# The last down block and the final norm made in two token halves

## The chip, the cores and the metric

The kernel runs on all 8 cores of one Trainium2 chip. Each core computes its own share of the tokens and never waits for another core. The time is device microseconds of the slowest core. Before the change three runs took 386.14, 386.19 and 386.55 us, so the median is 386.19 us.

## The reference, cut to what matters

One layer of a streaming encoder: a combined projection, two attention branches, a gated merge, a SwiGLU block and a final norm. All of it is float32. The part that the change touches is the end:

```python
def merge_and_ffn(x, ya, yb, ga, gb, w_oa, w_ob, w_out, g_ffn, w_gu, w_down):
    ...
    x = x + jnp.einsum('btd,de->bte', merged, w_out)
    h = rmsnorm(x, g_ffn)
    a, u = jnp.split(jnp.einsum('btd,df->btf', h, w_gu), 2, axis=-1)
    return x + jnp.einsum('btf,fd->btd', jax.nn.silu(a) * u, w_down)
...
y_prompt = rmsnorm(xp, g_final)     # x * rsqrt(mean(x*x over 1024 features) + eps) * g_final
y_sample = rmsnorm(xs, g_final)
```

The model width is 1024, the inner width 2816. There are 1024 prompt frames and 64 sample frames.

## The kernel before, in words

Each core owns 128 prompt frames and 8 sample frames, 136 tokens (`OWN`). From the attention on, everything is done for these 136 tokens alone. Activations lie with features on the 128 partitions and tokens along the free axis, so a tile `[128, 8, 136]` holds all 1024 features of the core's tokens. Weights are the stationary operand of TensorE and come in chunks of eight 128x128 blocks (512 KB) through a ring of 13 slots, loaded by SyncE's queue; tokens are the moving operand. A float32 product of the program appears in the trace as two passes, each a weight load (LDWEIGHTS) and a MATMUL.

The order of the work is written out by hand. The list `DENSE` names every accumulation group, the PSUM bank that it uses and which engine empties it; `EVENT` gives the value of the semaphore `pe_dense` at which a group is finished. The engines' programs are plain loops with semaphore waits.

The end of the program, in the order of the work:

- TensorE makes eight down blocks (L869). Block j gives output features 128j to 128j+127 for all 136 tokens: 22 products over the inner width, 44 passes.
- VectorE adds the residual to each finished block (L1519, `x2`, shown as `x` in the trace) and multiplies it by the norm's gain into `y_sb` (L1521).
- ScalarE squares each block of `x2` (L1141, `sq1`, shown as `sq`). GpSimd adds up the squares of blocks 0 to 6 in `sq_total` (L523).
- TensorE sums the squares over the partitions by multiplying with a matrix of ones: once for `sq_total` (L850) and once for the squares of block 7 (L852), in `mean_square(1)`, which comes behind the last down block.
- ScalarE takes the square root (L1128), VectorE the reciprocal (L1495), then VectorE multiplies `y_sb` by it in two instructions, features 0 to 511 and 512 to 1023 (L1527).
- SyncE sends each half of the features to memory as soon as it is there (L469) and waits for both transfers (L474). The program ends with that.

So everything behind the last down block is a chain through five engines in which one waits for the other.

Of the kernel before, what the change touches and what calls it, by code (L numbers as in the profile page):

```python
# [8 lines left out]
ALU = mybir.AluOpType  # L9
ACT = mybir.ActivationFunctionType  # L10
AX_X = mybir.AxisListType.X

NCORES = 8
P = 128
D = 1024
KD = D // P
# [5 lines left out]
NFF = FF // P  # L22
# [7 lines left out]
OWN_P = SEQ // NCORES  # L30
OWN_S = DEC // NCORES
OWN = OWN_P + OWN_S
OWN0 = SEQ - OWN_P
SAMPLE0 = SEQ
TC = SAMPLE0 + DEC
# [33 lines left out]
CH = {name: i for i, name in enumerate(CHUNKS)}  # L69
# [5 lines left out]
RAW_SLOT = [i % RING if i < WIDE_FROM else (RING + i - WIDE_FROM) % WIDE_RING for i in range(N_CHUNKS)]  # L75
# [24 lines left out]
DENSE = []  # L100
# [29 lines left out]
for _j in range(NFF):  # L130
    DENSE.append((("gu", _j, 0), (1 + 2 * _j) % 8, "dve"))
    DENSE.append((("gu", _j, 1), (2 + 2 * _j) % 8, "dve"))
    if _j == 0:
        DENSE.append((("norm", 0), 0, "act"))
for _j in range(KD):
    DENSE.append((("down", _j), (1 + _j) % 8, "sum"))
DENSE.append((("norm", 1), 1, "act"))

GROUP_AT = {g[0]: n for n, g in enumerate(DENSE)}
EMPTIED = []  # L140
# [10 lines left out]
EVENT, CHUNK_EVENT = {}, {}  # L151
# [29 lines left out]
        LOW_COUNT[_i] = len(LOW_COUNT) + 1  # L181


N_UNITS = 2 + HEADS
NEW_BANKS = [4, 5, 1, 2]
PV_BANK = [6, 7, 6, 7, 6, 6, 6, 6]
# [13 lines left out]
PAR = dict(g_mix=0, g_ffn=8, g_final=16, b_q=24, b_gate=32, b_ka=48, b_va=49, b_kb=50, sinks=55, sink_rows=63)  # L200
# [3 lines left out]
def build_program():  # L204
    nc = bass.Bass("TRN2", target_bir_lowering=False)
# [32 lines left out]
    with ExitStack() as ctx:  # L238
        cursor = [(nc.sbuf_base + 63) // 64 * 64]

        def place(name, shape, dt=F32, at=None):
            n = 4
            for s in shape[1:]:
                n *= s
            off = cursor[0] if at is None else at
            if at is None:
                cursor[0] += (n + 31) // 32 * 32
                assert cursor[0] <= nc.sbuf_usable_end, (name, cursor[0])
            else:
                assert off + n <= nc.sbuf_usable_end, name  # L250
            return nc.alloc_sbuf_tensor_at(name, shape, dt, offset=off)
# [3 lines left out]
        w_raw = place("w_raw", [P, WIDE_RING, 1024], at=W0)  # L255
# [8 lines left out]
        ones = place("ones", [P, P])  # L264
        par = place("par", [P, N_PAR])
        eps = place("eps", [P, 1])
# [49 lines left out]
        act = place("act", [P, NFF, OWN], at=KV0)  # L316
# [28 lines left out]
        x1 = place("x1", [P, KD, OWN])  # L345
        assert cursor[0] <= H1
        cursor[0] = H1
        PR0 = H0
# [4 lines left out]
        sq1 = place("sq1", [P, KD, OWN], at=PR0 + 4 * KD * OWN + 16 * OWN)  # L353
        rms = place("rms", [P, 2, OWN], at=PR0 + 8 * KD * OWN + 16 * OWN)
# [1 line left out]
        silu_in = place("silu_in", [P, 2, OWN], at=PR0 + 8 * KD * OWN + 32 * OWN)  # L356
        up = place("up", [P, 2, OWN], at=PR0 + 8 * KD * OWN + 40 * OWN)
        x2 = place("x2", [P, KD, OWN], at=PR0 + 8 * KD * OWN + 48 * OWN)
        y_sb = place("y_sb", [P, KD, OWN], at=PR0)
        sq_total = place("sq_total", [P, OWN], at=PR0 + 12 * KD * OWN + 48 * OWN)  # L360
        root_warm = place("root_warm", [P, 1], at=PR0 + 12 * KD * OWN + 52 * OWN)
        assert 12 * KD * OWN + 52 * OWN + 4 <= 8192 * 3
        ps = ctx.enter_context(nc.psum_tensor("ps", [P, 8, 512], F32))
# [21 lines left out]
        pe_dense, cache_used, cached_ready = new_sem("pe_dense"), new_sem("cache_used"), new_sem("cached_ready")  # L385
        x1_ready = new_sem("x1_ready")
        emptied = {"act": new_sem("emptied_act"), "gate": new_sem("emptied_gate"), "dve": new_sem("emptied_dve"), "sum": x1_ready}
# [13 lines left out]
        sq1_ready, sq_added = new_sem("sq1_ready"), new_sem("sq_added")  # L401
# [3 lines left out]
        def k8(t, slot):  # L405
            return t[:, slot, :].rearrange("p (k n) -> p k n", k=8)

        def landed_at(i):
            return landed[RAW_SLOT[i]], 16 * SLOT_USE[i]
# [37 lines left out]
        @block.sync  # L447
        def _(sp):
            sp.dma_start(par[:, :], par_d).then_inc(par_landed, 16)
            sp.dma_start(x_first[:, :, :], xown_d.rearrange("p (k n) -> p k n", k=KD)).then_inc(own_landed, 16)  # L450
            for i in range(N_CHUNKS):
                if SLOT_HELD[i] is not None:
                    sp.wait_ge(*raw_free(SLOT_HELD[i]))
                    if CHUNKS[SLOT_HELD[i]][0] == "x":
                        sp.wait_ge(squared, CHUNKS[SLOT_HELD[i]][1] + 3)
                elif i >= WIDE_FROM:

                    sp.wait_ge(pe_dense, EVENT[LAST_BEFORE])
                src = x_d[CHUNKS[i][1]] if CHUNKS[i][0] == "x" else wts_d[i]
                sp.dma_start(w_raw[:, RAW_SLOT[i], :], src).then_inc(landed[RAW_SLOT[i]], 16)  # L460
                if i == CH["vb", 1]:
                    sp.dma_start(x_smp[:, :, :], xsmp_d.rearrange("p (k n) -> p k n", k=KD)).then_inc(smp_landed, 16)
                if i == CH["x", 2]:
                    sp.dma_start(consts[:, :], const_d).then_inc(const_landed, 16)
            for half in range(2):

                sp.wait_ge(y_ready, half + 1)
                n = KD * OWN // 2
                sp.dma_start(y_d[:, n * half:n * half + n],  # L469
                             y_sb[:, 4 * half:4 * half + 4, :].rearrange("p k n -> p (k n)")).then_inc(y_stored, 16)  # L470

            sp.wait_ge(lf_stored, 16 * 2)
            sp.wait_ge(stored, 16 * 10)
            sp.wait_ge(y_stored, 16 * 2)  # L474
# [52 lines left out]
        def _(pe):  # L527
            def bank_free(n):

                if BEFORE[n] is not None:  # L530
                    eng, count = EMPTIED[BEFORE[n]]
                    pe.wait_ge(emptied[eng], count)
# [312 lines left out]
            def mean_square(x):  # L845

                n = GROUP_AT["norm", x]
                bank_free(n)
                pe.wait_ge(sq_added, (KD - 2) * (x + 1))
                nc.tensor.matmul(ps[:, DENSE[n][1], 0:OWN], ones[:, :], sq_total[:, :], start=True, stop=False)  # L850
                pe.wait_ge(sq1_ready, KD * (x + 1))
                nc.tensor.matmul(ps[:, DENSE[n][1], 0:OWN], ones[:, :], sq1[:, KD - 1, :], start=False, stop=True).then_inc(pe_dense, 1)  # L852

            for j in range(NFF):
                for x in range(2):
                    own_block(GROUP_AT["gu", j, x], CH["gu", 2 * j + x], h2, ready=h2_ready if j + x == 0 else None)
                if j == 0:
                    mean_square(0)
            for j in range(KD):
                n = GROUP_AT["down", j]  # L860
                bank_free(n)
                for k in range(NFF):
                    t = j * NFF + k
                    i = CH["down", t // 8]
                    if t % 8 == 0:
                        pe.wait_ge(*landed_at(i))
                    if j == 0:
                        pe.wait_ge(act_ready, k + 1)
                    last = nc.tensor.matmul(ps[:, DENSE[n][1], 0:OWN], k8(w_raw, RAW_SLOT[i])[:, t % 8, :], act[:, k, :], start=k == 0, stop=k == NFF - 1)  # L869
                    if t % 8 == 7 or k == NFF - 1:  # L870
                        last.then_inc(pe_dense, 1)
            mean_square(1)


        @block.scalar
        def _(a):
# [248 lines left out]
            def root_of(x):  # L1125
                n = GROUP_AT["norm", x]
                a.wait_ge(pe_dense, EVENT["norm", x])
                nc.scalar.activation(rms[:, 0, :], ps[:, DENSE[n][1], 0:OWN], ACT.Sqrt, scale=1.0 / D, bias=eps[:, :]).then_inc(emptied["act"], 1)  # L1128

            root_of(0)  # L1130

# [4 lines left out]
                    a.wait_ge(act_ready, j - 1)  # L1136
                nc.scalar.activation(silu_a[:, j % 2, :], silu_in[:, j % 2, :], ACT.Silu).then_inc(silu_ready, 1)  # L1137
            nc.scalar.activation(root_warm[:, :], eps[:, :], ACT.Sqrt)
            for j in range(KD):
                a.wait_ge(x1_ready, KD + j + 1)  # L1140
                nc.scalar.activation(sq1[:, j, :], x2[:, j, :], ACT.Square).then_inc(sq1_ready, 1)  # L1141
            root_of(1)


        @block.vector
        def _(v):
            steps = [0]

            def mark(ins):

                ins.then_inc(step, 1)
                steps[0] += 1

            def settle():

                v.wait_ge(step, steps[0])
# [334 lines left out]
                nc.vector.tensor_scalar(h2[:, j, :], x1[:, j, :], par[:, PAR["g_ffn"] + j:PAR["g_ffn"] + j + 1], None, ALU.mult).then_inc(h2_ready, 1)  # L1491

            def inverse_root(x):
                v.wait_ge(emptied["act"], EMPTIED[GROUP_AT["norm", x]][1])
                mark(nc.vector.reciprocal(rms[:, 1, :], rms[:, 0, :]))  # L1495
                settle()

            inverse_root(0)
# [14 lines left out]
                if j:  # L1513
                    gated(j - 1)
            gated(NFF - 1)
            for j in range(KD):
                n = GROUP_AT["down", j]
                v.wait_ge(pe_dense, EVENT["down", j])
                nc.vector.tensor_tensor(x2[:, j, :], ps[:, DENSE[n][1], 0:OWN], x1[:, j, :], ALU.add).then_inc(x1_ready, 1)  # L1519
                v.wait_ge(x1_ready, KD + j + 1)  # L1520
                scaled_x2 = nc.vector.tensor_scalar(y_sb[:, j, :], x2[:, j, :], par[:, PAR["g_final"] + j:PAR["g_final"] + j + 1], None, ALU.mult)  # L1521
                mark(scaled_x2)
            inverse_root(1)
            settle()
            for half in range(2):
                part = y_sb[:, 4 * half:4 * half + 4, :]
                nc.vector.tensor_tensor(part, part, rms[:, 1, :].unsqueeze(1).broadcast_to([P, 4, OWN]), ALU.mult).then_inc(y_ready, 1)  # L1527

    return nc

# [153 lines left out]
```

## Time and profile before

| what | value |
|---|---|
| median of the three runs | 386.19 us |
| the profiled execution's own time | 385.36 us |
| its span (slowest core, first to last instruction) | 383.8 us |
| spans of the eight cores | 381.9 to 383.8 us |
| granted TensorE clock of the cores | 0.994 to 0.998 |
| TensorE MATMUL busy | 361.6 us, 94% of the span, 3085 passes |
| TensorE weight loads busy | 346.2 us, 90% |
| VectorE / ScalarE / GpSimd busy | 42% / 30% / 5% |

The span counts from the first to the last instruction; the execution's own time has 1.56 us around it. TensorE's busy time is the time in which at least one pass is under way: passes overlap, so the mean duration of one pass (279 ns) is much longer than the distance between two of them.

### The profile page before, as it was taken

What the parts mean: (1) busy time and instruction counts of PE and PEld (TensorE: products, weight loads), DVE (VectorE), ACT (ScalarE), POOL (GpSimd) and SP (SyncE); (2) the same over time, 40 slices, a digit from 0 to 9 for tenths busy, and PEclk for the clock granted to TensorE, in tenths of its full rate; (3) what the DMA queues carried; (4) which work ended last, traced back from release to release, by engine and by line L of the source; (5) the groups of instructions that cost most, each with busy time, mean ns of one, the idle gap of its engine ahead of it and who ended that gap; (6) DMA issues with size and microseconds to landing.
All of it is one profiled execution on the core that took longest, in us unless ns stands there. A gap on an engine that the chain in (4) does not pass through costs nothing.

```text
span 383.8 us, 8398 instructions; the slowest of 8 cores (381.9 to 383.8 us)
## 1 busy us (share of the span) xinstructions
PE 361.6 (94%) x3085; PEld 346.2 (90%) x3085; DVE 162.4 (42%) x406; ACT 116.3 (30%) x286; POOL 18.3 (5%) x38
## 2 busy tenths in 40 slices
PE   0599999999999999999989999999999999999993
PEld 0599999999999999966778899999999999999993
DVE  3879999403319884433451224313212212111113
ACT  2968730245330416433534330113000000110000
POOL 0110000000100001510000000110000000000000
PEclk9999999999999999999999999999999999999998
DMA  6968131289400000999994399999999888999101
GB/s 166 257 221 283 57 110 55 76 281 271 144 0 2 0 2 5 290 332 304 341 325 166 131 263 333 343 338 340 301 323 281 275 297 277 287 281 295 50 2 58
DMA packets 22040, 78.34 MB, mean 204 GB/s; under 512 B 2856, under 2 KB 2984, under 8 KB 21864
## 3 DMA queue, kind: packets, MB, share of 16 engines
q1 hardware_dynamic: 20880, 74.46, 61.0%
q0 software_dynamic: 1120, 3.34, 3.3%
q8 instruction: 26, 0.43, 0.5%
q14 instruction: 14, 0.11, 0.1%
HBM read 76.18 MB, written 1.61 MB: 203 GB/s over the span
## 4 chain that ended last, share of the span: by engine, by line
PE 92%; DMA 2%; ACT 2%; DVE 2%; issue 1%; DVEq 0%; ACTq 0%; POOLq 0%
PE ps L552 40%; PE ps L869 11%; PE ps L539 10%; PE ps L541 9%; PE ps L540 9%; PE ps L690 2%; PE ps L659 2%; PE ps L718 2%; DMA wf_raw<-w_forget 2%; PE ps L766 1%; PE ps L825 1%; PE ps L712 1%; ACT h_hi L932 1%; PE ps L617 1%; PE ps L806 1%
## 5 line engine op out<-in xcount | busy, mean ns | idle before, releaser
L552 PE MATMUL ps<-h,w_raw 128*128 128x136 f32 x704 | 81.9, 279 | 0.0
L552 PEld LDWEIGHTS ps<-h,w_raw 128*128 128x128 f32 x704 | 81.7, 190 | 0.0
L539 PE MATMUL ps<-w_hi,h_hi 128*128 128x264 f32 (+3 forms) x144 | 42.7, 297 | 13.6 <-DVE w_lo L1160 13.6
L552 PE MATMUL ps<-h_own,w_raw 128*128 128x136 f32 x384 | 47.1, 281 | 0.1
L552 PEld LDWEIGHTS ps<-h_own,w_raw 128*128 128x128 f32 x384 | 45.3, 190 | 1.4 <-issue 1.2
L541 PE MATMUL ps<-w_hi,h_lo 128*128 128x264 f32 (+3 forms) x144 | 41.8, 290 | 0.0
L540 PE MATMUL ps<-w_lo,h_hi 128*128 128x264 f32 (+3 forms) x144 | 41.7, 290 | 0.0
L869 PE MATMUL ps<-act,w_raw 128*128 128x136 f32 x352 | 40.9, 279 | 0.0
L869 PEld LDWEIGHTS ps<-act,w_raw 128*128 128x128 f32 x352 | 40.8, 190 | 0.0
L539 PEld LDWEIGHTS ps<-w_hi,h_hi 128*128 128x128 f32 (+1 forms) x144 | 27.4, 190 | 13.6 <-issue 13.6
L539 PE MATMUL ps<-h_hi,w_hi 128*128 128x384 f32 (+1 forms) x112 | 36.7, 328 | 0.0
L541 PE MATMUL ps<-h_hi,w_lo 128*128 128x384 f32 (+1 forms) x112 | 36.4, 325 | 0.0
L540 PE MATMUL ps<-h_lo,w_hi 128*128 128x384 f32 (+1 forms) x112 | 36.4, 325 | 0.0
L540 PEld LDWEIGHTS ps<-w_lo,h_hi 128*128 128x128 f32 (+1 forms) x144 | 27.4, 190 | 0.0
L541 PEld LDWEIGHTS ps<-w_hi,h_lo 128*128 128x128 f32 (+1 forms) x144 | 27.4, 190 | 0.0
L1137 ACT ACTIVATE silu_a<-silu_in 128x136 f32<-128x136 f32 x22 | 6.9, 316 | 65.3 <-DVE silu_in L1512 65.3
L1160 DVE TENSOR_TENSOR w_lo<-w_raw,w_hi 128x1024 fp32r<-128x1024 f32 x10 | 12.0, 1223 | 23.4 <-ACT w_hi L884 23.4
L539 PEld LDWEIGHTS ps<-h_hi,w_hi 128*128 128x128 f32 x112 | 21.0, 188 | 0.5 <-issue 0.3
L540 PEld LDWEIGHTS ps<-h_lo,w_hi 128*128 128x128 f32 x112 | 21.0, 188 | 0.0
L541 PEld LDWEIGHTS ps<-h_hi,w_lo 128*128 128x128 f32 x112 | 21.0, 188 | 0.0
L1512 DVE TENSOR_TENSOR up<-ps,rms 128x136 f32<-128x136 f32 x22 | 6.6, 299 | 32.5 <-PE ps L552 32.4
L932 ACT ACTIVATE h_hi<-w_raw,par 128x128 fp32r<-128x128 f32 x56 | 17.1, 393 | 0.0
(244 smaller groups left out, 441.5 us busy)
## 6 DMA issues: line engine op xcount, KB each, us to landing
w_raw<-weights SPq DMA_DIRECT2D x132, 512.0 KB, 6.6
w_raw<-x_tiles SPq DMA_DIRECT2D x7, 512.0 KB, 6.1
window_bias_sb<-window_bias POOLq DMA_DIRECT2D x1, 1024.0 KB, 7.0
x_first<-x_own SPq DMA_DIRECT2D x1, 544.0 KB, 6.9
x_own_sb<-x_own POOLq DMA_DIRECT2D x1, 544.0 KB, 11.2
y<-y_sb SPq DMA_DIRECT2D x2, 272.0 KB, 2.1
bv_rows<-b_values POOLq DMA_DIRECT2D x1, 260.0 KB, 8.0
x_smp<-x_sample_rows SPq DMA_DIRECT2D x1, 256.0 KB, 9.1
```

Of the source, the lines that this page charges most:

```text
L539: nc.tensor.matmul(out, l_hi, r_hi, start=start, stop=False)
L540: nc.tensor.matmul(out, l_hi, r_lo, start=False, stop=False)
L541: return nc.tensor.matmul(out, l_lo, r_hi, start=False, stop=stop)
L552: last = nc.tensor.matmul(ps[:, DENSE[n][1], 0:OWN] if out is None else out, w[:, k, :], x[:, y, 0:OWN], start=y == 0, stop=y == len(kts) - 1)
L659: nc.tensor.matmul(ps[:, 2 * e + c, :], qb[rows, p, :], k_t[rows, p, cols], start=True, stop=False)
L690: last = nc.tensor.transpose(ps[:, 4 + half, P * x:P * x + P], src, ident)
L718: last = nc.tensor.matmul(ps[rows, PV_BANK[v], 0:P], v_tok[:, kt, dims], src[:, 256 * kt + P * e:256 * kt + P * e + P], start=kt == 0, sto ...
L869: last = nc.tensor.matmul(ps[:, DENSE[n][1], 0:OWN], k8(w_raw, RAW_SLOT[i])[:, t % 8, :], act[:, k, :], start=k == 0, stop=k == NFF - 1)
L932: nc.scalar.activation(h_hi[:, k, c0:c0 + w], src[:, k, 0:w], ACT.Copy, scale=par[:, PAR["g_mix"] + k:PAR["g_mix"] + k + 1]).then_inc(h_hi ...
L1137: nc.scalar.activation(silu_a[:, j % 2, :], silu_in[:, j % 2, :], ACT.Silu).then_inc(silu_ready, 1)
L1160: nc.vector.tensor_tensor(half_of(w_lo, i), raw_part(i), half_of(w_hi, i).bitcast(F32), ALU.subtract).then_inc(lo_done, 1)
L1512: nc.vector.tensor_tensor(dst[:, j % 2, :], ps[:, DENSE[n][1], 0:OWN], rms[:, 1, :], ALU.mult).then_inc(emptied["dve"], 1)
```

## The change

The last of the eight down blocks is made twice with half of the tokens each: tokens 0 to 67 and tokens 68 to 135 (`HALF` = 68). The final norm, the multiplication and the output go by these token halves as well. `y_sb` is laid out half by half, so that each half is one piece in memory. The products of the first half's norm stand within the second half's products, ahead of its thirteenth (`NORM_AT` = 12).

```diff
-for _j in range(KD):
-    DENSE.append((("down", _j), (1 + _j) % 8, "sum"))
-DENSE.append((("norm", 1), 1, "act"))
+for _j in range(KD - 1):
+    DENSE.append((("down", _j), 1 + _j, "sum"))
+DENSE += [(("last", 0), 0, "sum"), (("norm", 1), 2, "act"), (("last", 1), 1, "sum"), (("norm", 2), 3, "act")]
...
-        y_sb = place("y_sb", [P, KD, OWN], at=PR0)
+        y_sb = place("y_sb", [P, 2, KD, HALF], at=PR0)
...
             def mean_square(x):
 
                 n = GROUP_AT["norm", x]
+                cols = slice(HALF * (x - 1), HALF * x) if x else slice(0, OWN)
+                out = ps[:, DENSE[n][1], 0:HALF if x else OWN]
                 bank_free(n)
-                pe.wait_ge(sq_added, (KD - 2) * (x + 1))
-                nc.tensor.matmul(ps[:, DENSE[n][1], 0:OWN], ones[:, :], sq_total[:, :], start=True, stop=False)
-                pe.wait_ge(sq1_ready, KD * (x + 1))
-                nc.tensor.matmul(ps[:, DENSE[n][1], 0:OWN], ones[:, :], sq1[:, KD - 1, :], start=False, stop=True).then_inc(pe_dense, 1)
+                pe.wait_ge(sq_added, (KD - 2) * (2 if x else 1))
+                nc.tensor.matmul(out, ones[:, :], sq_total[:, cols], start=True, stop=False)
+                pe.wait_ge(sq1_ready, 2 * KD + x - 1 if x else KD)
+                nc.tensor.matmul(out, ones[:, :], sq1[:, KD - 1, cols], start=False, stop=True).then_inc(pe_dense, 1)
...
-            for j in range(KD):
+            for j in range(KD - 1):
                 n = GROUP_AT["down", j]
...
-            mean_square(1)
+            for h in range(2):
+                n = GROUP_AT["last", h]
+                bank_free(n)
+                for k in range(NFF):
+                    t = (KD - 1) * NFF + k
+                    i = CH["down", t // 8]
+                    if t % 8 == 0 and h == 0:
+                        pe.wait_ge(*landed_at(i))
+                    if h and k == NORM_AT:
+                        mean_square(1)
+                    last = nc.tensor.matmul(ps[:, DENSE[n][1], 0:HALF], k8(w_raw, RAW_SLOT[i])[:, t % 8, :], act[:, k, HALF * h:HALF * h + HALF], start=k == 0, stop=k == NFF - 1)
+                last.then_inc(pe_dense, 1)
+            mean_square(2)
...
-            for j in range(KD):
+            for j in range(KD - 1):
                 a.wait_ge(x1_ready, KD + j + 1)
                 nc.scalar.activation(sq1[:, j, :], x2[:, j, :], ACT.Square).then_inc(sq1_ready, 1)
-            root_of(1)
+            for h in range(2):
+                cols = slice(HALF * h, HALF * h + HALF)
+                a.wait_ge(x1_ready, 2 * KD + h)
+                nc.scalar.activation(sq1[:, KD - 1, cols], x2[:, KD - 1, cols], ACT.Square).then_inc(sq1_ready, 1)
+                root_of(1 + h)
...
-            inverse_root(1)
-            settle()
-            for half in range(2):
-                part = y_sb[:, 4 * half:4 * half + 4, :]
-                nc.vector.tensor_tensor(part, part, rms[:, 1, :].unsqueeze(1).broadcast_to([P, 4, OWN]), ALU.mult).then_inc(y_ready, 1)
...
+            for j in range(KD - 1):
+                residual(j, GROUP_AT["down", j], slice(0, OWN), OWN, y_sb[:, :, j, :], KD + j + 1)
+            for h in range(2):
+                cols = slice(HALF * h, HALF * h + HALF)
+                residual(KD - 1, GROUP_AT["last", h], cols, HALF, y_sb[:, h, KD - 1, :], 2 * KD + h)
+                inverse_root(1 + h)
+                settle()
+                nc.vector.tensor_tensor(y_sb[:, h, :, :], y_sb[:, h, :, :], rms[:, 1, cols].unsqueeze(1).broadcast_to([P, KD, HALF]), ALU.mult).then_inc(y_ready, 1)
```

`residual` does for a block, or for a half of the last one, what the loop on L1519 and L1521 did. SyncE sends `y_sb[:, half, :, :]`, the same number of bytes as before, and the host puts the halves back in order.

TensorE's end of program before, from the last down block's second chunk on; in brackets the semaphores that a row waits for, `sq_119` is `sq1`:

```order
L869 MATMUL ps<-act,w_raw 128x136 [waits landed8]
L869 MATMUL ps<-act,w_raw 128x136 x7
L869 MATMUL ps<-act,w_raw 128x136 [waits landed9]
L869 MATMUL ps<-act,w_raw 128x136 x7
L850 MATMUL ps<-sq_total,ones 128x136 [waits x1_ready,sq_added]
L852 MATMUL ps<-sq_119,ones 128x136 [waits sq1_ready]
```

The same place after the change (line numbers are those of the changed kernel):

```order
L886 MATMUL ps<-act,w_raw 128x68 [waits landed8]
L886 MATMUL ps<-act,w_raw 128x68 x7
L886 MATMUL ps<-act,w_raw 128x68 [waits landed9]
L886 MATMUL ps<-act,w_raw 128x68 x7
L886 MATMUL ps<-act,w_raw 128x68 [waits x1_ready]
L886 MATMUL ps<-act,w_raw 128x68 x11
L854 MATMUL ps<-sq_total,ones 128x68 [waits x1_ready,sq_added]
L856 MATMUL ps<-sq_119,ones 128x68 [waits sq1_ready]
L886 MATMUL ps<-act,w_raw 128x68 x10
L854 MATMUL ps<-sq_total,ones 128x68 [waits x1_ready,sq_added]
L856 MATMUL ps<-sq_119,ones 128x68 [waits sq1_ready]
```

The block's 22 products of 136 columns became 44 of 68 columns, and the first half's two norm products stand between the second half's twelfth and thirteenth.

VectorE's end of program before, from the seventh down block on (`x_124` is `x2`, `x_115` is `x1`):

```order
L1519 TENSOR_TENSOR x_124<-ps,x_115 128x136 [waits pe_dense]
L1521 TENSOR_SCALAR y_sb<-x_124,par 128x136 [waits x1_ready]
L1519 TENSOR_TENSOR x_124<-ps,x_115 128x136 [waits pe_dense]
L1521 TENSOR_SCALAR y_sb<-x_124,par 128x136 [waits x1_ready]
L1495 RECIPROCAL rms<-rms 128x136 [waits emptied_act]
L1527 TENSOR_TENSOR y_sb<-y_sb,rms 128x544 [waits dve_step]
L1527 TENSOR_TENSOR y_sb<-y_sb,rms 128x544
```

The same place after the change:

```order
L1541 TENSOR_TENSOR x_124<-ps,x_115 128x136 [waits pe_dense]
L1544 TENSOR_SCALAR y_sb<-x_124,par 128x2x68 [waits x1_ready]
L1541 TENSOR_TENSOR x_124<-ps,x_115 128x68 [waits pe_dense]
L1544 TENSOR_SCALAR y_sb<-x_124,par 128x68 [waits x1_ready]
L1517 RECIPROCAL rms<-rms 128x68 [waits emptied_act]
L1553 TENSOR_TENSOR y_sb<-y_sb,rms 128x544 [waits dve_step]
L1541 TENSOR_TENSOR x_124<-ps,x_115 128x68 [waits pe_dense]
L1544 TENSOR_SCALAR y_sb<-x_124,par 128x68 [waits x1_ready]
L1517 RECIPROCAL rms<-rms 128x68 [waits emptied_act]
L1553 TENSOR_TENSOR y_sb<-y_sb,rms 128x544 [waits dve_step]
```

One reciprocal of 136 became two of 68, and of the two multiplications one now stands ahead of the second half's residual sum.

## Rows read from the trace of the kernel before

**Rows 1.** The page: granted TensorE clock in 40 slices; chain's shares by line.

```profile
PEclk9999999999999999999999999999999999999998
...
PE ps L552 40%; PE ps L869 11%; PE ps L539 10%; PE ps L541 9%; PE ps L540 9%; PE ps L690 2%; PE ps L659 2%; PE ps L718 2%; DMA wf_raw<-w_forget 2%; PE ps L766 1%; PE ps L825 1%; PE ps L712 1%; ACT h_hi L932 1%; PE ps L617 1%; PE ps L806 1%
```

**Rows 2.** The page, costliest groups: line, shapes, count | busy us, mean ns | idle.

```profile
L869 PE MATMUL ps<-act,w_raw 128*128 128x136 f32 x352 | 40.9, 279 | 0.0
```

**Rows 3.** Timeline from 376.5 us: start us, duration us, instruction, [idle before <-releaser].

```profile
376.28 0.51 PE L869 MATMUL ps<-act,w_raw 128*128 128x136 f32 x3
...
376.63 0.40 PE L850 MATMUL ps<-sq_total,ones 128*128 128x136 f32 x2
376.90 0.30 DVE L1519 TENSOR_TENSOR x<-ps,x 128x136 f32<-128x136 f32 x1 [4.40 <-PE ps L869]
377.29 0.32 ACT L1141 ACTIVATE sq<-x 128x136 f32<-128x136 f32 x1 [4.78 <-DVE x L1519]
...
377.75 0.47 PE L852 MATMUL ps<-sq,ones 128*128 128x136 f32 x2 [0.73 <-ACT sq L1141]
378.32 0.37 ACT L1128 ACTIVATE rms<-ps,eps 128x136 f32<-128x136 f32 x1 [0.71 <-PE ps L852]
378.80 1.00 DVE L1495 RECIPROCAL rms<-rms 128x136 f32<-128x136 f32 x1 [1.20 <-ACT rms L1128]
379.97 1.36 DVE L1527 TENSOR_TENSOR y_sb<-y_sb,rms 128x544 f32<-128x544 f32 x2 [0.17 <-DVE rms L1495]
380.77 0.98 SPq L469 DMA_DIRECT2D y<-y_sb  x2
```

**Rows 4.** The page, DMA issues: count, KB each, median us to landing.

```profile
y<-y_sb SPq DMA_DIRECT2D x2, 272.0 KB, 2.1
```

**Rows 5.** Timeline of TensorE from 330 us, the down products.

```profile
335.86 40.94 PE L869 MATMUL ps<-act,w_raw 128*128 128x136 f32 x352
```

**Rows 6.** Timeline of TensorE at 90.68 us, products that move 128 columns.

```profile
90.68 1.95 PE L617 MATMUL ps<-consts_sb,inv_tok 128*128 128x128 f32 x16
```

**Rows 7.** Timeline of TensorE at 219 us, a product that moves 64 columns.

```profile
219.10 0.33 PE L816 MATMUL ps<-pa_new_t,vc_a 128*128 128x64 f32 x2
```

**Rows 8.** Line L816's instructions: duration ns min/median/max, first and last start us.

```profile
L816 PE MATMUL ps<-pa_new_t,vc_a x2: 219/247/275, 219.1 to 219.2; 128*128 128x64 f32 x2
```

**Rows 9.** Timeline of TensorE at 22 us, a product that moves one column.

```profile
22.10 0.28 PE L541 MATMUL ps<-w_hi,h_lo 128*64 128x264 f32 x1
22.22 0.28 PE L575 MATMUL ps<-ones,own_sum 128*128 128x1 f32 x2
```

**Rows 10.** Line L575's instructions: duration ns min/median/max, first and last start us.

```profile
L575 PE MATMUL ps<-ones,own_sum x2: 166/208/250, 22.2 to 22.2; 128*128 128x1 f32 x2
```

**Rows 11.** Timeline of the weight loads (PEld) at 22 us.

```profile
22.10 0.31 PEld L575 LDWEIGHTS ps<-ones,own_sum 128*128 128x128 f32 x2
22.33 0.19 PEld L539 LDWEIGHTS ps<-w_hi,h_hi 128*128 128x128 f32 x1
22.44 0.19 PEld L540 LDWEIGHTS ps<-w_lo,h_hi 128*128 128x128 f32 x1
```

**Rows 12.** Groups by line and shape, VectorE and ScalarE at other widths.

```profile
L1174 DVE TENSOR_TENSOR own_sum<-sq 128x136 f32<-128x136 f32 x1 | 0.3, 301 | 0.5 <-DVE sq L1169 0.5
L1174 DVE TENSOR_TENSOR tile_sum<-sq 128x64 f32<-128x64 f32 x1 | 0.2, 225 | 0.1
L1190 DVE RECIPROCAL inv_tok<-root_tok 128x1 f32<-128x1 f32 x8 | 1.3, 158 | 1.5 <-ACT root_tok L938 1.4
L938 ACT ACTIVATE root_tok<-ps,eps 128x1 f32<-128x1 f32 x8 | 2.1, 260 | 21.6 <-PE ps L575 21.6
L911 ACT ACTIVATE sq<-x_smp 128x512 f32<-128x512 f32 x1 | 0.6, 615 | 0.0
```

**Rows 13.** Stretches around the end: length, busy PE, PEld, DVE, ACT, POOL (instructions), PEclk, DMA.

```profile
378.22:380.95 2.73, 0.00 (x1) 0.00 (x0) 1.98 (x3) 0.37 (x1) 0.00 (x0) 1.00 0.00 0
380.95:383.80 2.85, 0.00 (x0) 0.00 (x0) 0.38 (x1) 0.00 (x0) 0.00 (x0) 0.50 0.50 196
```

More of the change, by code:

```diff
@@ L32 @@
 OWN = OWN_P + OWN_S
+HALF = OWN // 2
 OWN0 = SEQ - OWN_P
@@ L181 @@
         LOW_COUNT[_i] = len(LOW_COUNT) + 1
+NORM_AT = 12
 N_UNITS = 2 + HEADS
@@ L469, in _ @@
                 sp.dma_start(y_d[:, n * half:n * half + n],
-                             y_sb[:, 4 * half:4 * half + 4, :].rearrange("p k n -> p (k n)")).then_inc(y_stored, 16)
+                             y_sb[:, half, :, :].rearrange("p k n -> p (k n)")).then_inc(y_stored, 16)
             sp.wait_ge(lf_stored, 16 * 2)
@@ L1127, in root_of @@
                 a.wait_ge(pe_dense, EVENT["norm", x])
-                nc.scalar.activation(rms[:, 0, :], ps[:, DENSE[n][1], 0:OWN], ACT.Sqrt, scale=1.0 / D, bias=eps[:, :]).then_inc(emptied["act"], 1)
+                cols = slice(HALF * (x - 1), HALF * x) if x else slice(0, OWN)
+                nc.scalar.activation(rms[:, 0, cols], ps[:, DENSE[n][1], 0:HALF if x else OWN], ACT.Sqrt, scale=1.0 / D, bias=eps[:, :]).then_inc(emptied["act"], 1)
             root_of(0)
@@ L1493, in inverse_root @@
             def inverse_root(x):
+                cols = slice(HALF * (x - 1), HALF * x) if x else slice(0, OWN)
                 v.wait_ge(emptied["act"], EMPTIED[GROUP_AT["norm", x]][1])
-                mark(nc.vector.reciprocal(rms[:, 1, :], rms[:, 0, :]))
+                mark(nc.vector.reciprocal(rms[:, 1, cols], rms[:, 0, cols]))
                 settle()
@@ L1515, in _, with residual @@
             gated(NFF - 1)
[L1516 to L1522, printed above, removed]
-            inverse_root(1)
-            settle()
-            for half in range(2):
-                part = y_sb[:, 4 * half:4 * half + 4, :]
-                nc.vector.tensor_tensor(part, part, rms[:, 1, :].unsqueeze(1).broadcast_to([P, 4, OWN]), ALU.mult).then_inc(y_ready, 1)
+            def residual(j, n, cols, width, out, ready):
+                v.wait_ge(pe_dense, EVENT[DENSE[n][0]])
+                nc.vector.tensor_tensor(x2[:, j, cols], ps[:, DENSE[n][1], 0:width], x1[:, j, cols], ALU.add).then_inc(x1_ready, 1)
+                v.wait_ge(x1_ready, ready)
+                src = x2[:, j, cols] if width == HALF else x2[:, j, :].rearrange("p (h n) -> p h n", h=2)
+                mark(nc.vector.tensor_scalar(out, src, par[:, PAR["g_final"] + j:PAR["g_final"] + j + 1], None, ALU.mult))
+            for j in range(KD - 1):
[6 more added lines that the diff above has]
+                nc.vector.tensor_tensor(y_sb[:, h, :, :], y_sb[:, h, :, :], rms[:, 1, cols].unsqueeze(1).broadcast_to([P, KD, HALF]), ALU.mult).then_inc(y_ready, 1)
     return nc
@@ L1666 @@
     r = run_bass_kernel_spmd(_program(), in_maps, core_ids=list(range(NCORES))).results
-    y = [r[c]["y"].reshape(P, KD, OWN).transpose(2, 1, 0).reshape(OWN, D) for c in range(NCORES)]
+    y = [r[c]["y"].reshape(P, 2, KD, HALF).transpose(1, 3, 2, 0).reshape(OWN, D) for c in range(NCORES)]
     kb = [r[c]["kb"].transpose(2, 1, 0).reshape(OWN_P + DEC, 512) for c in range(NCORES)]
```

## The prediction

> **What bounds the kernel now.** I read the page first. TensorE is under way through almost the whole span at the full granted clock, and the chain that ended last runs over its products; the down products alone are 11% of it [rows 1]. They show no idle time before any of their 352 passes [rows 2]: the weights had always landed, so every nanosecond added to a pass of the last block moves the end. Then I read the timeline behind the last product [rows 3]. The last pass begins at 376.28 + 0.51 - 0.28 = 376.51 us. From there one engine waits for the other: residual sum at 376.90, square at 377.29, norm product at 377.75, root at 378.32, reciprocal at 378.80 (1.00 us long), the two multiplications from 379.97 to 381.33, and the second transfer, which needs 2.1 us to land [rows 4]. TensorE has nothing to do there but the norm's four passes, of which the first two (L850, [rows 3]) run under the wait for the square. So the end is a latency chain of some 7 us behind a stage that TensorE bounds. The change shortens the chain's links and pays for it in TensorE's passes. The question is what a pass of half the width costs.
>
> **The price of a half-width pass.** The down products start every (40.94 - 0.28) / 351 = 0.1158 us [rows 2, 5]. Is that the streaming of 136 columns, or the weight load that each pass brings? The trace has narrower passes with a full 128x128 load, which tell the two apart.
> - 128 columns: 16 passes in 1.95 us, the last 0.28 long, so (1.95 - 0.28) / 15 = 0.1115 us [rows 6]. By width alone it would be 0.1158 x 128 / 136 = 0.109.
> - 64 columns: two passes end 0.33 us after the first began [rows 7]; one alone takes 0.219 [rows 8]. So the second came through 0.33 - 0.219 = 0.11 us after the first. By width alone it would be 0.054.
> - one column: the pair takes 0.28 us [rows 9], one alone 0.166 [rows 10], so 0.11 us again. The loads say the same without the modelled ends: the second begins at 22.10 + 0.31 - 0.19 = 22.22, the next at 22.33 and 22.44 [rows 11].
>
> So below about 130 columns a pass doesn't get cheaper: its load of 128x128 float32 takes 0.11 us, hides behind the previous pass while that is at least as long, and is the distance itself where it is shorter. I take 0.1115, the row with the most passes of its kind. The lower bound is 0.109 (the pairs, within their rounding), the upper bound 0.1158, what a full-width pass takes.
>
> **The change part by part.**
> - Last block: 44 passes of 0.1158 = 5.10 us become 88 of 0.1115 = 9.81 us: +4.72. Nothing hides it, since TensorE is what the end waits for.
> - The norm of the first half: two products, four passes, now stand inside the second half: 4 x 0.1115 = +0.45. They wait for the first half's square. Count from the first pass of the second half, T: the last pass of the first half began at T - 0.11 and takes 0.22, VectorE's sum begins 0.11 after its end and takes 0.23, the square begins 0.10 later and takes 0.26, and TensorE is released another 0.11 on, at T + 0.92. The norm stands 24 passes in, at T + 2.68. No wait. The waits on `sq_added` and the banks are for work done microseconds ago.
> - Together the last pass begins 4.72 + 0.45 = 5.17 us later than before.
> - The chain behind it, for 68 columns, by straight lines between the widths that the trace has. The last pass 0.279 to 0.22 (0.219 at 64 columns, [rows 8]): -0.06. Residual sum 0.30 to 0.23 (301 ns at 136, 225 at 64, [rows 12]): -0.07. Square 0.32 to 0.26 (615 ns at 512, [rows 12]): -0.06. Norm product: two loads as before, the last pass shorter: -0.06. Root 0.37 to 0.32 (260 ns at one column, [rows 12]): -0.06. Reciprocal 1.00 to 0.58 (158 ns at one column, [rows 12], so 6.26 ns per column): -0.42. Multiplications: one of 544 elements remains behind the last product instead of two; half of 1.36 [rows 3]: -0.68. Sum: -1.41.
> - The last transfer has the same 272 KB, and its rows in memory are as long as before. Alone on the queue it may land sooner than behind its neighbour, or not; the rows don't tell two such transfers apart, so I take 0 and allow 0.2 each way.
> - Work laid under the second half: VectorE's reciprocal and multiplication of the first half must be out of the way when the second half's sum is due. The first half's last norm pass begins at T + 27 x 0.1115 = T + 3.01; with 0.22 for the pass, 0.10 to the root, 0.32 for it, 0.10 to the reciprocal, 0.58, 0.17 and 0.73 for the multiplication it ends at T + 5.23. The last product begins at T + 47 x 0.1115 = T + 5.24, and its sum would begin 0.33 later, at T + 5.57. So there is 0.34 us to spare. If that is gone, the sum waits by as much. SyncE's first transfer is issued there too and is over before the second is ready.
> - The gain of seven earlier blocks writing `y_sb` in two pieces of 68, and ScalarE's and GpSimd's order: each ends microseconds before it is needed (in block 7's rows the writer runs beside the square, [rows 3]), so nothing, as long as VectorE doesn't take over 0.3 us more for it.
>
> Sum: +5.17 - 1.41 = +3.76 us. The sum is made on the profiled execution, which took 385.36 us: 389.1. The median of the runs stands 0.83 above it, so I put the difference on the median: 386.19 + 3.76 = 389.95, say 390.0 us. With 0.109 per pass it is 92 x 0.109 - 5.10 - 1.41 = +3.5, with 0.1158 it is +4.1; with 0.3 for the chain's lines and the transfer the forecast's own range is 389.4 to 390.7.
>
> **The rivals.**
> - Not slower: the passes go at their width, because the loads are drawn ahead in a long run of equal products, where the trace has only pairs of narrow ones. Then a pass costs 0.1158 / 2 = 0.058, the block's 88 cost the same 5.10 as before, the norm +0.23, and the covered chain is late: it ends at T + 27 x 0.058 + 2.22 = T + 3.79, the sum would be due at T + 47 x 0.058 + 0.33 = T + 3.06, so it waits 0.73. In all +0.23 + 0.73 - 1.41 = -0.45: 385.7 us. It decides as soon as a pass falls under 0.07 us. For it speaks only that no long run of narrow passes is in the trace; against it that the run of 16 passes at 128 columns already takes more than its width, 0.1115 to 0.109 [rows 6]. The Trainium skill ("TensorE: Matmul & The Clock Gate", Back-to-back issue gap) has the start-to-start distance of an isolated product as columns over the clock plus 2.5 ns; for a float32 pass, which the rows show at two cycles a column, that would make 59 ns and this rival's time. The pairs of 64 columns and of one, at 0.11, go against it.
> - In between: loads overlap in part, say 0.085 us a pass. Then 88 x 0.085 - 5.10 = +2.38, norm +0.34, VectorE late by 27 x 0.085 + 2.22 - (47 x 0.085 + 0.33) = 0.19, chain -1.41: +1.50, 387.7 us.
> - Much slower: behind so short a pass a load can't run at all, and load and pass follow each other: 0.1115 + 0.058 = 0.17. Then 88 x 0.17 - 5.10 = +9.86, norm +0.68, chain -1.41: +9.1, 395.3 us. The pair of 64 columns speaks against it: it would have ended 0.17 apart and did 0.11 [rows 7, 8]. A fall of the granted clock in the halves would cost in the same direction; in the trace it came at 380.95, 2.7 us after TensorE had stopped altogether [rows 13], and the halves always have a pass under way.
>
> **How the numbers follow.** A measurement of this kernel can't tell less than about 0.2%, 0.8 us, from no change. The forecast (390.0) gets 0.87, the rival at full width 0.05 (four fifths of it within 0.2%, one fifth faster), the one in between 0.05, the slow one 0.03. The forecast and the last two are slower: 0.95; within 0.2% 0.04; faster 0.01. The range that holds the time 8 times in 10 is the forecast's own, widened a little at both ends for a chain that comes out 0.3 us off: 389.0 to 391.0. To reach the full-width rival it would have to span 5 us for one chance in twenty.
>
> **What would show it.** Right: the passes of the last block 0.11 us apart, its 92 passes some 10.2 us long, weight loads without a gap, the first half's norm products without idle time before them, the reciprocal at 0.55 to 0.6 us, one multiplication behind the last product, and from the last product's start to the end of the span about 5.9 us instead of 7.3. Wrong: passes 0.06 us apart; TensorE idle ahead of the first half's norm; VectorE still multiplying when the last product ends; a last transfer that takes much more or less than 2.1 us.

## The result and the profile after

The changed kernel takes 390.06 us (median of 5 runs) where the kernel before took 386.14 us (5 runs on the same chip): ratio 1.0100, 95% interval 1.0072 to 1.0128. It is 3.9 us slower; 3.76 had been forecast. One of the five runs of the changed kernel took 413.3 us, with two of its cores at a granted clock of 0.92; the ratios here and below leave such runs out, the medians do not, and the other four runs have a median of 389.5 us.

The span of the profiled execution is 387.4 us (its own time 388.98) where it was 383.8 (385.36). TensorE has 48 passes more (3133 for 3085) and is busy 366.9 us instead of 361.6, so TensorE has 5.3 us more to do. The groups from 371 us on, grouped by shape (columns as in [rows 2]), show the last block and what stands behind it:

```profile
L886 PE MATMUL ps<-act,w_raw 128*128 128x68 f32 x88 | 10.1, 274 | 0.0
L886 PEld LDWEIGHTS ps<-act,w_raw 128*128 128x128 f32 x88 | 10.0, 192 | 0.0
L1553 DVE TENSOR_TENSOR y_sb<-y_sb,rms 128x544 f32<-128x544 f32 x2 | 1.5, 726 | 0.3 <-DVE rms L1517 0.3
L1517 DVE RECIPROCAL rms<-rms 128x68 f32<-128x68 f32 x2 | 1.2, 578 | 4.0 <-ACT rms L1145 4.0
L856 PE MATMUL ps<-sq,ones 128*128 128x68 f32 x4 | 0.8, 281 | 0.6 <-ACT sq L1162 0.6
L854 PE MATMUL ps<-sq_total,ones 128*128 128x68 f32 x4 | 0.8, 275 | 0.0
```

A pass of 68 columns is on record for 274 ns, hardly less than the 279 ns of 136 columns [rows 2], and 88 of them hold TensorE for 10.1 us. Idle time before them is 0.0: nothing was waited for. The weight loads (PEld) are busy for 10.0 us of the same stretch, without idle time too. The timeline of TensorE gives their distance (start us, duration us, count):

```profile
371.42 7.70 PE L886 MATMUL ps<-act,w_raw 128*128 128x68 f32 x68
378.96 0.39 PE L854 MATMUL ps<-sq_total,ones 128*128 128x68 f32 x2
379.18 0.39 PE L856 MATMUL ps<-sq,ones 128*128 128x68 f32 x2
379.40 2.40 PE L886 MATMUL ps<-act,w_raw 128*128 128x68 f32 x20
381.64 0.39 PE L854 MATMUL ps<-sq_total,ones 128*128 128x68 f32 x2
```

From 371.42 to 381.64 us there are 68 + 2 + 2 + 20 = 92 passes: 10.22 / 92 = 0.111 us each. The norm of the first half stands among them like any other pass, without a wait. The chain behind the last product, in the timeline of all engines, answers to [rows 3]:

```profile
380.08 0.58 DVE L1517 RECIPROCAL rms<-rms 128x68 f32<-128x68 f32 x1 [2.94 <-ACT rms L1145]
380.83 0.73 DVE L1553 TENSOR_TENSOR y_sb<-y_sb,rms 128x544 f32<-128x544 f32 x1 [0.17 <-DVE rms L1517]
...
381.64 3.82 SPq L471 DMA_DIRECT2D y<-y_sb  x2
...
381.91 0.23 DVE L1541 TENSOR_TENSOR x<-ps,x 128x68 f32<-128x68 f32 x1 [0.34 <-PE ps L886]
382.23 0.26 ACT L1162 ACTIVATE sq<-x 128x68 f32<-128x68 f32 x1 [2.25 <-DVE x L1541]
...
382.63 0.41 PE L856 MATMUL ps<-sq,ones 128*128 128x68 f32 x2 [0.61 <-ACT sq L1162]
383.14 0.32 ACT L1145 ACTIVATE rms<-ps,eps 128x68 f32<-128x68 f32 x1 [0.65 <-PE ps L856]
383.56 0.58 DVE L1517 RECIPROCAL rms<-rms 128x68 f32<-128x68 f32 x1 [1.06 <-ACT rms L1145]
384.31 0.73 DVE L1553 TENSOR_TENSOR y_sb<-y_sb,rms 128x544 f32<-128x544 f32 x1 [0.17 <-DVE rms L1517]
```

The last product's record begins at 379.40 + 2.40 - 0.27 = 381.53 us. From there to the end of the span it is 5.87 us, where it was 7.3. So the chain did get shorter by the 1.4 us that had been forecast, and the last block, with the first half's norm in it, got longer by 5.1.

### The profile page after: what moved, and what is told of

It reads as the page before. It is cut to its first block, busy times and chain, and to the rows that moved or that the text cites. A ratio compares the mean times of both kernels' runs of the same rounds, so it can differ in the third digit from the quotient of the medians.

```text
span 387.4 us, 8510 instructions; the slowest of 8 cores (385.2 to 387.4 us)
## 1 busy us (share of the span) xinstructions
PE 366.9 (95%) x3133; PEld 351.4 (91%) x3133; DVE 163.1 (42%) x409; ACT 116.9 (30%) x288; POOL 18.3 (5%) x38
## 4 chain that ended last, share of the span: by engine, by line
PE 93%; DMA 2%; ACT 2%; DVE 1%; issue 1%; DVEq 0%; ACTq 0%; POOLq 0%
PE ps L554 40%; PE ps L541 10%; PE ps L543 9%; PE ps L542 9%; PE ps L873 9%; PE ps L886 3%; PE ps L692 2%; PE ps L661 2%; PE ps L720 2%; DMA wf_raw<-w_forget 2%; PE ps L768 1%; PE ps L827 1%; PE ps L714 1%; ACT h_hi L948 1%; PE ps L619 1%
## 5 line engine op out<-in xcount | busy, mean ns | idle before, releaser
L873 PE MATMUL ps<-act,w_raw 128*128 128x136 f32 x308 | 35.8, 279 | 0.0
L873 PEld LDWEIGHTS ps<-act,w_raw 128*128 128x128 f32 x308 | 35.8, 190 | 0.0
L1541 DVE TENSOR_TENSOR x<-ps,x 128x136 f32<-128x136 f32 (+1 forms) x9 | 2.6, 284 | 34.9 <-PE ps L873 30.4
```

## The experiments

Runs of different kernels differ by some tenths of a microsecond before they reach the last block, so beside the times I compare one stretch of the profiles: from the last block's first pass to the end of the span. It is 371.53 to 383.8 = 12.3 us for the kernel before (start worked out from [rows 5]: 335.86 + 308 x 0.1158) and 371.42 to 387.4 = 16.0 us for the changed kernel, +3.7.

**The products alone (e1_products_alone).** The kernel before, with nothing but the last block's products split:

```diff
+            for h, k in [(h, k) for h in range(2) for k in range(NFF)]:
...
+                cols = slice(68 * h, 68 * h + 68)
+                last = nc.tensor.matmul(ps[:, DENSE[n][1], cols], k8(w_raw, RAW_SLOT[i])[:, t % 8, :], act[:, k, cols], start=k == 0, stop=k == NFF - 1)
```

> The kernel before with only the products of the change: the last down block as 2 x 22 products of 68 columns, norm and output at full width as before. Load theory (a pass is as long as its 128x128 weight load, 0.1117 us, however few columns it moves): 88 x 0.1117 - 44 x 0.1158 = +4.7 us, 390.9 us, and from the last product's start to the end of the span 7.3 us as before. Rival (the loss comes from the norm's products and waits that stand inside the block, and the passes are cheap): not over +1 us, 386.1 to 387.1 us.

Measured: 390.22 us beside 385.62, ratio 1.0113 (1.0073 to 1.0153). Timeline of TensorE:

```profile
371.66 9.94 PE L880 MATMUL ps<-act,w_raw 128*128 128x68 f32 x88
381.44 0.45 PE L850 MATMUL ps<-sq_total,ones 128*128 128x136 f32 x2
```

The 88 passes fill 371.66 to 381.44, 0.111 us each, with no norm among them. The stretch is 371.66 to 388.6 = 16.9 us, +4.6. The loss is the products' alone; the rest of the change, taken from there, gives back 0.9 us (16.9 to 16.0): 1.4 of the chain less 0.45 for the first half's norm.

**The same block twice in a row (e2_same_block_twice).** The products alone with `for k in range(NFF) for h in range(2)`, the halves in two banks.

> The products alone in another order: for each of the 22 weight blocks of the last down block first tokens 0 to 67, then 68 to 135, into two banks, so that the same 128x128 block is the stationary operand twice in a row; the chain at full width, with the residual of the last block in two sums of 68 (+0.2 us). Load theory (each pass brings its load, whatever was loaded before): passes 0.1117 us apart, the block 9.8 us, 391 us. Rival (a block that is there already is not loaded again, or its second load is hidden): 0.085 us or less apart, 7.5 us or less, under 388.8 us.

Measured: 392.22 us beside 386.15, ratio 1.0142 (1.0082 to 1.0202). The slowest core of the profile came to the last block 3 us later than in the other kernels; the stretch is 17.1 us, 0.1 above the products alone, where 0.2 had been expected for the second sum. Timeline of its TensorE and its loads:

```profile
374.92 9.91 PEld L881 LDWEIGHTS ps<-act,w_raw 128*128 128x128 f32 x88
375.04 9.94 PE L881 MATMUL ps<-act,w_raw 128*128 128x68 f32 x88
```

88 loads and 9.94 us for the passes, as in the products alone: a block that has just been used is loaded again, and the order of the products doesn't help.

**A short load (e3_short_load).** The products alone, with half of the stationary columns; the last 64 output features of the last block are left out.

```diff
-nc.tensor.matmul(ps[:, DENSE[n][1], cols], k8(w_raw, RAW_SLOT[i])[:, t % 8, :], act[:, k, cols], ...)
+nc.tensor.matmul(ps[0:64, DENSE[n][1], cols], k8(w_raw, RAW_SLOT[i])[:, t % 8, 0:64], act[:, k, cols], ...)
```

> As the products alone, but each of the 88 passes of the last block loads only 64 of the 128 stationary columns (the block's last 64 output features are left out); width moved, number of passes and order stay. Load theory: the load of 64 columns took 0.055 us in the kernel before (the two passes for 64 tokens at 25.4 us), below the 0.058 us of 68 moved columns, so passes 0.058 to 0.062 us apart, the block 5.1 to 5.5 us, 386.1 to 386.6 us. Rival (each pass has a fixed price of 0.11 us, in issue or accumulation, whatever it loads): 0.11 us apart, 390.9 us.

Measured: 385.88 us beside 385.62, ratio 1.0001 (0.9983 to 1.0019). Timeline:

```profile
371.89 5.42 PE L880 MATMUL ps<-act,w_raw 128*64 128x68 f32 x88
377.24 0.50 PE L850 MATMUL ps<-sq_total,ones 128*128 128x136 f32 x2
```

The same 88 passes, the same width moved, and the block takes 5.35 us instead of 9.8: 0.061 us each. This is the run that decides against a fixed price per pass. A pass with half of the stationary columns also writes half of the output features, and this run can't part the two; but the pairs that move a single column, and so write a single column of output, were 0.11 us apart as well [rows 9, 10], which leaves the load. The Trainium skill ("TensorE: Matmul & The Clock Gate", LDWEIGHTS) has the load grow with its columns, at 1.2 columns per nanosecond: an estimate of 107 ns for 128 and 53 for 64. The runs agree at the full granted clock, with 111 ns for 128 and, for 64, no more than 61 ns, about what the moved columns take anyway (0.1158 / 2 = 0.058 us).

**The chain alone (e4_chain_alone).** The changed kernel with full-width products and everything behind them in halves; VectorE makes both reciprocals first and then both multiplications.

```diff
-            for h in range(2):
-                n = GROUP_AT["last", h]
...
+            n = GROUP_AT["last", 0]
...
+                last = nc.tensor.matmul(ps[:, DENSE[n][1], 0:OWN], k8(w_raw, RAW_SLOT[i])[:, t % 8, :], act[:, k, :], start=k == 0, stop=k == NFF - 1)
```

> The change with the last block's products at full width again (22 of 136 columns, both halves end together), and the residual, square, norm, root, reciprocal, multiplication and output in token halves behind it (VectorE: both sums, both reciprocals, both multiplications). Load theory with cover (the chain's gain of 1.4 us exists only because the first half's half of it ran under products): VectorE has the same work behind the last product, the second transfer is issued 4.8 to 5.1 us after the last pass began, before 4.9; no change, 386.0 to 386.4 us. Rival (narrower links alone make the chain shorter, the cover isn't needed): -1.0 to -1.4 us, 384.7 to 385.1 us.

Measured: 385.94 us beside 385.62, ratio 0.9999 (0.9980 to 1.0018). Timeline:

```profile
371.03 5.26 PE L883 MATMUL ps<-act,w_raw 128*128 128x136 f32 x44
...
378.04 0.58 DVE L1516 RECIPROCAL rms<-rms 128x68 f32<-128x68 f32 x1 [0.56 <-ACT rms L1143]
...
378.79 0.58 DVE L1516 RECIPROCAL rms<-rms 128x68 f32<-128x68 f32 x1 [0.17 <-DVE rms L1516]
379.47 1.36 DVE L1554 TENSOR_TENSOR y_sb<-y_sb,rms 128x544 f32<-128x544 f32 x2
```

Two short reciprocals and the wait between them take 0.58 + 0.17 + 0.58 where one took 1.00 [rows 3], and the multiplications stay 1.36. The other links get shorter, but from the start of the last pass (371.03 + 5.26 - 0.28 = 376.01) to the first multiplication it is 3.46 us, as before (376.51 to 379.97). Halves alone, in this order, gain nothing: the changed kernel's 1.4 us come from work that runs under products, and that cover costs a second load of the last block's weights.

**The first half's norm later (e5_norm_later).** The changed kernel with `NORM_AT = 18`.

> The changed kernel with the first half's norm ahead of the second half's nineteenth product instead of the thirteenth. Cover theory: the first half's chain comes 12 passes x 0.1117 = 1.34 us later and had 0.34 us to spare, so VectorE's sum of the second half begins 1.0 us late: 391.0 us, and VectorE goes from the first half's multiplication straight into that sum. Rival (the place of the norm makes no difference, because something else is late): 390.0 us.

Measured: 390.68 us beside 385.62, ratio 1.0134 (1.0087 to 1.0180). Timeline:

```profile
381.60 1.06 PE L886 MATMUL ps<-act,w_raw 128*128 128x68 f32 x8
...
383.03 0.72 DVE L1553 TENSOR_TENSOR y_sb<-y_sb,rms 128x544 f32<-128x544 f32 x1 [0.17 <-DVE rms L1517]
383.67 0.22 DVE L1541 TENSOR_TENSOR x<-ps,x 128x68 f32<-128x68 f32 x1
...
384.39 0.57 PE L856 MATMUL ps<-sq,ones 128*128 128x68 f32 x2 [1.51 <-ACT sq L1162]
```

VectorE goes from the first half's multiplication straight into the second half's sum. The last product's record began at 382.38 (381.60 + 1.06 - 0.28) and its sum would have been due 0.38 later, so it is 0.9 us late. The stretch is 372.27 to 389.4 = 17.1 us, 1.1 above the changed kernel: 0.9 for that and 0.16 for the norm product, 0.57 instead of 0.41 us. The windows of this run tell why (columns as in [rows 13]):

```profile
383.80:384.36 0.56, 0.00 (x0) 0.00 (x1) 0.35 (x2) 0.26 (x1) 0.00 (x0) 1.00 0.00 0
384.36:385.00 0.64, 0.57 (x2) 0.40 (x2) 0.00 (x0) 0.00 (x0) 0.00 (x0) 0.61 0.51 204
```

TensorE's granted clock fell to its lower level after 1.5 us without work, in the very stretch of the last two passes. The times alone don't separate this kernel from the changed one (390.68 and 390.06 us, intervals overlapping); the profile does.

**An uneven cut (e8_uneven).** The changed kernel cut at token 104, with `NORM_AT = 8`.

```diff
-HALF = OWN // 2
+CUT = [0, 104, OWN]
```

> The changed kernel cut at token 104 instead of 68, with the first part's norm ahead of the second part's ninth product. Load theory: passes of 104 and of 32 columns both 0.1117 us apart, so the two parts' 88 passes cost 9.8 us as before; the chain behind the last product is shorter by the lines of the prediction (reciprocal 0.35 for 0.58 us, multiplication of 256 for 544 elements 0.43 for 0.73, the other links 0.03 each): -0.7 us, 5.2 us from the last pass to the end, 389.3 us, still 3 us above before. Rival (passes at their width): 0.089 and 0.027 us apart, the block about 5.1 us, under 386 us.

Measured: 390.63 us beside 386.15, ratio 1.0118 (1.0072 to 1.0164). Timeline of TensorE; the second row counts only the passes from 381.32 us on:

```profile
378.93 3.87 PE L888 MATMUL ps<-act,w_raw 128*128 128x32 f32 x28
...
381.32 1.47 PE L888 MATMUL ps<-act,w_raw 128*128 128x32 f32 x6
```

The expected 0.7 us didn't reach the end: the stretch is 371.80 to 387.7 = 15.9 us, 0.1 below the even cut. From 378.93 to 381.32 there are 22 passes 0.109 us apart, of 32 columns, so the load theory holds there; from then on they are (1.47 - 0.40) / 5 = 0.21 us apart. The windows of the run (same columns) show what happened:

```profile
379.80:381.20 1.40, 1.40 (x15) 1.40 (x15) 1.23 (x2) 0.00 (x0) 0.00 (x0) 1.00 0.00 0
381.20:381.50 0.30, 0.30 (x4) 0.30 (x4) 0.30 (x1) 0.00 (x0) 0.00 (x0) 0.72 0.00 0
381.50:382.80 1.30, 1.30 (x8) 1.30 (x8) 0.14 (x1) 0.00 (x0) 0.00 (x0) 0.50 0.19 77
```

The granted clock went from 2.4 to 1.2 GHz while TensorE was busy in every slice. From the last pass (begun at 381.32 + 1.47 - 0.40 = 382.39) to the end it is 5.3 us, close to the 5.2 expected; but the block's last passes came 0.1 us later each, so the last pass begins 10.6 us after the block's first, where it was 10.1 in the even cut, and that uses the gain up. It is not this core alone. On five of the eight cores the clock fell while the passes of 32 columns were running, earliest on core 1, whose windows follow (same columns); on the other three it fell only behind the last of them.

```profile
376.00:378.60 2.60, 2.60 (x25) 2.60 (x25) 0.58 (x2) 0.59 (x2) 0.00 (x0) 1.00 0.00 0
378.60:382.00 3.40, 3.40 (x19) 3.40 (x18) 1.49 (x2) 0.00 (x0) 0.00 (x0) 0.51 0.25 104
```

**One link shortened instead of covered (e6_log_exp).** The kernel before, with root and reciprocal replaced on ScalarE:

```diff
+            nc.scalar.activation(rms[:, 0, :], ps[:, DENSE[n][1], 0:OWN], ACT.Ln, scale=1.0 / D, bias=eps[:, :]).then_inc(emptied["act"], 1)
+            a.wait_ge(emptied["act"], EMPTIED[n][1])
+            nc.scalar.activation(rms[:, 1, :], rms[:, 0, :], ACT.Exp, scale=-0.5).then_inc(inverse_sem, 1)
```

> The kernel before (full-width last block) with one link of the end chain shortened instead of covered: the root and VectorE's reciprocal of 136 columns (1.00 us) are replaced by logarithm and exponential of half of its negative, both on ScalarE, whose tables are loaded ahead as before. Theory (behind the last product every link counts, and no weight load is added): the reciprocal's 1.00 us and 0.1 to reach VectorE give way to an exponential of about 0.32 us with about 0.06 to 0.1 ahead of it: -0.6 to -0.75 us in the chain, last pass to end of span 6.6 instead of 7.3 us, 385.0 to 385.3 us beside 385.6 to 386.2 of before. Rival (the end is set by the transfers, or the tables are loaded again in the chain, 1.28 us): no gain, or +0.6 us.

Measured: 385.35 us beside 385.67, ratio 0.9987 (0.9974 to 0.9999). Timeline:

```profile
377.27 0.37 ACT L1146 ACTIVATE rms<-ps,eps 128x136 f32<-128x136 f32 x1 [0.71 <-PE ps L853]
377.73 0.32 ACT L1148 ACTIVATE rms<-rms 128x136 f32<-128x136 f32 x1
378.15 1.36 DVE L1533 TENSOR_TENSOR y_sb<-y_sb,rms 128x544 f32<-128x544 f32 x2 [1.61 <-ACT rms L1148]
```

From the root's start to the multiplication it is 0.88 us instead of 1.65 (379.97 - 378.32, [rows 3]): the 0.77 us are there, a little more than expected. Of them about 0.5 reach the end: from the last pass's start to the end of the span (375.47 to 382.3) it is 6.8 us instead of 7.3, where 6.6 had been expected, as the second transfer took 2.7 us from its issue to the end in this profile and 2.4 in that of before. It is faster than the kernel before, by an interval that just excludes no change.

**The last multiplication shared (e7_split_output).** As the logarithm and exponential, with feature blocks 0 and 1 on GpSimd.

> As the logarithm and exponential, and the last multiplication shared: GpSimd takes feature blocks 0 and 1 (272 columns; 0.47 us for 136 in the trace before, so 0.85 to 0.95), VectorE 2 and 3 (272, about 0.44) and then 4 to 7 (544, 0.73). Theory (each link counts): the second transfer is issued about 0.28 us sooner than with the whole on VectorE, last pass to end 6.3 us, 384.8 to 385.1 us. Rival (the two engines slow each other, or the first transfer, now waiting for GpSimd, lands last): 0 to +0.5 us against the logarithm and exponential alone.

Measured: 385.44 us beside 385.67, ratio 0.9995 (0.9983 to 1.0006). The groups from 378 us on:

```profile
L1538 DVE TENSOR_TENSOR y_sb<-y_sb,rms 128x544 f32<-128x544 f32 x1 | 1.3, 1278 | 0.0
L529 POOL TENSOR_TENSOR y_sb<-y_sb,rms 128x272 f32<-128x272 f32 x1 | 1.0, 1016 | 6.1 <-ACT rms L1153 6.1
L1538 DVE TENSOR_TENSOR y_sb<-y_sb,rms 128x272 f32<-128x272 f32 x1 | 0.4, 442 | 1.6 <-ACT rms L1153 1.6
```

The timeline of the two engines:

```profile
379.24 1.64 DVE L1538 TENSOR_TENSOR y_sb<-y_sb,rms 128x272 f32<-128x272 f32 x2 [1.61 <-ACT rms L1153]
379.28 1.02 POOL L529 TENSOR_TENSOR y_sb<-y_sb,rms 128x272 f32<-128x272 f32 x1 [6.06 <-ACT rms L1153]
```

The expectation missed. VectorE's 544 elements take 1.28 us beside GpSimd's 272, where they took 0.73 alone; its two parts last from 379.24 to 380.88 us, 1.64 us instead of the 1.36 for the whole. So the sharing costs more than it spares, and this kernel can't be told from the one before. The Trainium skill ("GPSIMD Engine Reference", Specifications) has GpSimd's way to SBUF shared with VectorE and in contention where VectorE's instruction reads two inputs there; this multiplication does. The trace agrees for the 544 elements; VectorE's first 272, begun 0.04 us ahead of GpSimd's instruction, took the 0.44 us that had been expected of them alone.

## Why the prediction was right, and where it wasn't

- **A half-width pass costs its load.** Forecast 0.1115 us from the runs of 128, 64 and one column; measured 0.111 in the changed kernel. The products alone show that the loss is theirs, the short load that it goes with the stationary columns and not with the number of passes. The two products of the trace that moved few columns were enough to tell.
- **+4.72 for the block and +0.45 for the first half's norm, 5.17 together.** The last product begins 5.0 us later on the clock of the span (381.53 for 376.51), and the block began 0.1 us earlier there, so 5.1.
- **No wait of the first half's norm.** None is on record; its passes follow the products.
- **The chain, -1.41.** Sum 0.23, square 0.26, norm product 0.41, root 0.32, reciprocal 0.58: each as worked out from the other widths. Two links missed by 0.05 each. The one multiplication left takes 0.73 where I had counted half of 1.36. And of the last pass I took 0.22 us for the record, from a pass with none just ahead of it; the second pass of that pair took 0.275 [rows 8], and so does the last one here. VectorE's sum begins 0.38 us after its start, where it was 0.39 before, so the 0.06 that I counted didn't come. That the whole still came out at 1.4 is luck, as the last transfer made up for both (below).
- **0.34 us to spare on VectorE.** The first half's multiplication ends at 380.83 + 0.73 = 381.56, the second half's sum begins at 381.91: 0.35. The later norm shows what happens when it is gone.
- **The last transfer.** From its issue to the end of the span 2.3 us instead of 2.4: I had counted nothing here, and 0.1 is within the 0.2 allowed.
- **The clock.** The forecast was right that it wouldn't fall within the halves (1.00 up to 384.05 us, a microsecond behind the last norm product; on the other seven cores too it held to the end of the block). But the reason that I gave, that a pass is always under way, doesn't hold: with 32 columns it fell under just such passes. I had written this rival off on a reason that the trace of before couldn't support, so this step came out right by luck.

The sum was +3.76 and the profiled spans differ by 3.6, the medians by 3.9 (3.4 with the 389.5 us). The rival at full width (385.7 us) falls with the first timeline, the one in between with the distance of 0.111 us, the serial one (0.17 us) too.

```profile
376.30:381.80 5.50, 5.50 (x52) 5.50 (x50) 1.79 (x4) 0.58 (x2) 0.00 (x0) 1.00 0.00 0
...
383.05:384.05 1.00, 0.00 (x0) 0.00 (x0) 0.49 (x1) 0.32 (x1) 0.00 (x0) 1.00 0.15 54
384.05:387.40 3.35, 0.00 (x0) 0.00 (x0) 0.81 (x2) 0.00 (x0) 0.00 (x0) 0.50 0.21 83
```

These are windows of the changed kernel's second half and of the time behind its last norm product (columns as in [rows 13]): the clock held under the passes of 68 columns and fell in a stretch in which TensorE had no more work, as in the kernel before.

## What to carry to other kernels

Before you split a product's moving side to overlap its tail, compare the moved columns' time with the weight load's: in this kernel a float32 pass of 136 columns stood just above its load (0.116 to 0.111 us), so the split bought a second load of every block in full. An overlap is worth its cover minus its price; here 1.4 us of chain for 5.1 us of passes. Where the chain is what hurts, shorten a link first: replacing one reciprocal of 136 columns gave 0.77 us of chain without a single pass more, of which about 0.5 reached the end.

## What the runs showed that I had not expected

- The granted clock can fall under a TensorE that the profile calls busy throughout: with passes of 32 columns it went from 1.00 to 0.50 at about 381.3 us on the core shown, and in the course of the block on four others; with passes of 68 it held to the end of the products on all eight cores of the changed kernel. At the lower level the passes of 32 columns were 0.21 us apart instead of 0.11, so a load of 128 columns slows down with the clock. What in the narrower passes brings the clock down, these runs don't show.
- VectorE's multiplication of 544 elements took 1.28 us instead of 0.73 beside a GpSimd multiplication of 272 (e7_split_output).
